# Prompt attention scores: bias rows prepared by ScalarE, masked by GpSimd, added and maximised by one VectorE instruction

### What is the reference?

```python
def fox_attend(q, k, v, cq, ck, q_pos, k_pos):
    s = jnp.einsum('bqhd,bkhd->bhqk', q, k, preferred_element_type=jnp.float32) * (HEAD_DIM ** -0.5)
    s = s + (jnp.transpose(cq, (0, 2, 1))[:, :, :, None] - jnp.transpose(ck, (0, 2, 1))[:, :, None, :])
    s = jnp.where(k_pos[None, :] <= q_pos[:, None], s, -jnp.inf)
    p = jax.nn.softmax(s, axis=-1)
    return jnp.einsum('bhqk,bkhd->bqhd', p.astype(v.dtype), v)

def fox_prompt(q, k, v, logf):
    c = jnp.cumsum(logf, axis=1)
    ...
    def block(args):
        qi, ci, i = args
        q_pos = i * Q_BLOCK + jnp.arange(Q_BLOCK)
        return fox_attend(qi, k, v, ci, c, q_pos, k_pos)
```

### What does the change do?

Before, VectorE treats a block in three instructions: it adds the query's bias and subtracts the key's (scalar_tensor_tensor, from PSUM), adds the causal mask to the last 128 columns, and reduces to the negated maximum. Now ScalarE writes the negated key row plus the query's bias into a new buffer bk (two of them), one round ahead, right after the exponentials of the round; GpSimd adds the causal mask there; VectorE adds bk to the scores in PSUM, negates the sum and takes its minimum in one tensor_tensor_reduce. The exponential takes the negated scores with scale -1. In round 4c-1 ScalarE's block_bias for block 8c waits for the cb load of the new pair of heads, which SyncE still issues at the start of its round 4c.

```diff
+        bk = [place(f"bk{n}", [P, TP], F32, at + 2 * CH)[0] for n, at in enumerate((hh_at, hl_at))]
...
             def head_cums(c):
                 if c:
-                    sp.wait_ge(s_sbr, 8 * c)
+                    sp.wait_ge(s_bk_of, 8 * c)
...
+            def block_masked(k):
+                n = (head_block(k)[1] + 1) * P
+                pool.wait_ge(s_bk_of, k + 1)
+                g.tensor_tensor(bk[k % 2][:, n - P:n], bk[k % 2][:, n - P:n], causal[:, :], ALU.add).then_inc(s_bkm, 1)
...
             bias_of_keys(0)
+            block_masked(0)
+            block_masked(1)
             for n in range(NROUND):
...
                 if n < PAIRS:
                     block_scaled(2 * n)
                     block_scaled(2 * n + 1)
+                if n + 1 < PAIRS:
+                    block_masked(2 * n + 2)
+                    block_masked(2 * n + 3)
...
                 act.wait_ge(s_sb, k + 1)
-                A(sb[:, k % 2, 0:n], sb[:, k % 2, 0:n], ACT.Exp, bias=rmax[:, r:r + 1],
+                A(sb[:, k % 2, 0:n], sb[:, k % 2, 0:n], ACT.Exp, scale=-1.0, bias=rmax[:, r:r + 1],
                   accum_out=rsum[:, r:r + 1]).then_inc(s_pe, 1)
+            def block_bias(k):
+                h, w = head_block(k)
+                n = (w + 1) * P
+                if k >= 2:
+                    act.wait_ge(s_sb, k - 1)
+                if w == 0:
+                    act.wait_ge(s_cb, 32 * (h // 2) + 32)
+                if k == 0:
+                    act.wait_ge(s_miscd, 8)
+                A(bk[k % 2][:, 0:n], cb[h % 2][:, 0:n], ACT.Identity, scale=-1.0, bias=cq[:, w * NH + h:w * NH + h + 1])\
+                 .then_inc(s_bk_of, 1)
...
+                if n == 0:
+                    block_bias(0)
+                    block_bias(1)
                 if n < PAIRS:
                     block_exp(2 * n)
                     block_exp(2 * n + 1)
+                if n + 1 < PAIRS:
+                    block_bias(2 * n + 2)
+                    block_bias(2 * n + 3)
                 if n % 2 and 3 <= n < 3 + 2 * NB:
                     batch_exps((n - 3) // 2)
...
                 dve.wait_ge(s_s, k + 1)
+                dve.wait_ge(s_bkm, k + 1)
                 if k >= 2:
                     dve.wait_ge(s_tr, k - 1)
-                if w == 0:
-                    dve.wait_ge(s_cb, 32 * (h // 2) + 32)
-                V.scalar_tensor_tensor(sb[:, k % 2, 0:n], p_bank[k % 2][:, 0:n], cq[:, w * NH + h:w * NH + h + 1],
-                                       cb[h % 2][:, 0:n], ALU.add, ALU.subtract).then_inc(s_sbr, 1)
-                dve.wait_ge(s_sbr, k + 1)
-                V.tensor_tensor(sb[:, k % 2, n - P:n], sb[:, k % 2, n - P:n], causal[:, :], ALU.add).then_inc(s_dve, 1)
-                st.tick()
-                after()
-                V.tensor_reduce(rmax[:, r:r + 1], sb[:, k % 2, 0:n], AX.X, ALU.max, negate=True).then_inc(s_sb, 1)
+                V.tensor_tensor_reduce(out=sb[:, k % 2, 0:n], in0=p_bank[k % 2][:, 0:n], in1=bk[k % 2][:, 0:n], scale=-1.0,
+                                       scalar=-MASKED, op0=ALU.add, op1=ALU.min, accum_out=rmax[:, r:r + 1])\
+                 .then_inc(s_sb, 1)
```

More of the change, by code:

```diff
@@ L355, in build @@
         s_qd = sem("q_side_by_side")
-        s_s, s_sbr, s_sb, s_pe, s_rcp = (sem(n) for n in ("p_scored", "p_read", "p_biased", "p_exp", "p_inverse"))
+        s_s, s_sb, s_pe, s_rcp = (sem(n) for n in ("p_scored", "p_biased", "p_exp", "p_inverse"))
+        s_bk_of, s_bkm = sem("block_bias"), sem("block_masked")
         s_pn, s_po, s_pod = (sem(n) for n in ("p_norm", "p_valued", "p_out"))
```

### What does the profiler show before the change?

How to read it: one execution, slowest core, us unless ns; L and a number is a source line. 1 busy time by engine, 2 the same in 40 slices (tenths; PEclk the granted TensorE clock), 3 DMA queues, 4 the chain that set the end, 5 groups by cost and what they waited for, 6 DMA issues and landing times.

```text
span 1458.5 us, 34454 instructions
## 1 busy us (share of the span) xinstructions
PE 1395.5 (96%) x13989; PEld 1303.2 (89%) x13989; DVE 721.0 (49%) x1258; ACT 488.2 (33%) x718; POOL 603.2 (41%) x337
## 2 busy tenths in 40 slices
PE   6998998988999999999999999998999999999998
PEld 5896767767899999999999998867999999999998
DVE  5646888873535444014443367667365430144411
ACT  4375333322233222312223352237433321222221
POOL 3322332322335554445543464432255554355431
PEclk9999999998999999999999999999999999999999
DMA  6417899978322322332312546642223223322122
GB/s 185 131 54 243 289 336 319 364 267 276 120 74 77 96 83 75 88 115 83 89 55 64 147 132 162 161 118 68 61 88 96 84 76 90 101 87 86 54 84 74
DMA packets 245642, 191.60 MB, mean 131 GB/s; under 512 B 11970, under 2 KB 204947, under 8 KB 245451
## 3 DMA queue, kind: packets, MB, share of 16 engines
q1 hardware_dynamic: 244273, 187.71, 42.0%
q0 software_dynamic: 656, 2.13, 0.5%
q10 hardware_dynamic: 605, 0.24, 0.1%
HBM read 173.03 MB, written 6.04 MB: 123 GB/s over the span
## 4 chain that ended last, share of the span: by engine, by line
PE 73%; DVE 3%; ACT 1%; issue 1%; POOL 1%; DMA 0%; DVEq 0%; ACTq 0%; POOLq 0%
PE banks L1823 65%; PE banks L2265 2%; PE banks L2089 1%; PE banks L1840 1%; PE banks L2211 1%; PE banks L2028 1%; DVE k_grp L1317 0%; PE banks L1970 0%; PE banks L2268 0%; POOL sb L706 0%; DMA u_sh<-u 0%; POOL u_sh L790 0%; PE banks L2217 0%; PE banks L1857 0%; PE banks L2061 0%
## 5 line engine op out<-in xcount | busy, mean ns | idle before, releaser
L685 POOL TENSOR_TENSOR w_l<-w_raw,w_h 128x1024 fp32r<-128x1024 f32 (+2 forms) x195 | 439.5, 2255 | 400.7 <-ACT w_h L835 380.7
L1823 PE MATMUL banks<-xa_h,w_h 128*128 128x272 f32 x1856 | 388.1, 290 | 4.1 <-DVE tmp L1650 3.3
L1823 PE MATMUL banks<-xa_h,w_l 128*128 128x272 f32 x1856 | 384.5, 289 | 0.0
L1823 PE MATMUL banks<-xa_l,w_h 128*128 128x272 f32 x1856 | 383.1, 288 | 0.0
L1823 PEld LDWEIGHTS banks<-xa_h,w_h 128*128 128x128 f32 x1856 | 293.0, 189 | 6.4 <-issue 5.0
L1823 PEld LDWEIGHTS banks<-xa_l,w_h 128*128 128x128 f32 x1856 | 292.3, 189 | 0.0
L1823 PEld LDWEIGHTS banks<-xa_h,w_l 128*128 128x128 f32 x1856 | 290.3, 189 | 0.0
L835 ACT ACTIVATE w_h<-w_raw 128x1024 fp32r<-128x1024 f32 (+2 forms) x193 | 185.2, 961 | 199.5 <-PE banks L1823 199.4
L1823 PE MATMUL banks<-h_h,w_h 128*128 128x272 f32 x928 | 193.5, 290 | 0.3 <-DVE x L1589 0.3
L1823 PE MATMUL banks<-h_h,w_l 128*128 128x272 f32 x928 | 192.8, 289 | 0.0
L1823 PE MATMUL banks<-h_l,w_h 128*128 128x272 f32 x928 | 192.2, 289 | 0.0
(11 more groups left out here) (301 smaller groups left out, 1667.9 us busy)
## 6 DMA issues: line engine op xcount, KB each, us to landing
w_raw<-in_w_up SPq DMA_DIRECT2D x88, 512.0 KB, 3.7
k_grp<-in_cache_k SPq DMA_DIRECT2D x128, 256.0 KB, 4.5
v_pg<-in_cache_v SPq DMA_DIRECT2D x120, 256.0 KB, 4.8
w_raw<-in_w_in SPq DMA_DIRECT2D x24, 512.0 KB, 6.4
w_raw<-in_w_down SPq DMA_DIRECT2D x32, 384.0 KB, 3.3
w_raw<-in_w_pw SPq DMA_DIRECT2D x24, 512.0 KB, 4.1
w_raw<-in_w_down SPq DMA_DIRECT2D x32, 320.0 KB, 3.2
w_raw<-in_w_out SPq DMA_DIRECT2D x8, 512.0 KB, 6.2
```

The source lines that it names most:

```text
L685: g.tensor_tensor(w_l[:, slot, 0:n], w_raw[:, slot, 0:n], w_h[:, slot, 0:n].bitcast(F32), ALU.subtract).then_inc(s_lo, 1)
L1823: ins = mm(out[:, half, 0:HT], w, v[:, half * HT:(half + 1) * HT], start=first and t == 0 and n == 0, stop=last and t == phase.tiles - 1 a ...
```

### How long did it take before?

| what | value |
|---|---|
| median of 3 runs | 1461.29 us (1457.95 to 1469.23) |
| profiled execution: its span | 1458.5 us |
| PE busy over the span | 1395.5 us (96%) |
| DVE, ACT, POOL busy over the span | 721.0, 488.2, 603.2 us |
| rounds 0 to 15 in the trace (first bias to last) | about 130 to 333 us |
| window 200 to 250 us: PE, DVE, ACT, POOL busy | 43.27, 42.80, 14.55, 13.39 us |
| window 250 to 300 us: PE, DVE, ACT, POOL busy | 48.87, 43.12, 17.81, 15.91 us |
| granted TensorE clock in these two windows | 0.93, 1.00 |

### What happened to the run time?

New time over old: 1.0118, so slower.

The changed kernel took 1478.53 us (median of 4 runs, 1476.91 to 1480.28) against 1459.62 us of the kernel before: a ratio of 1.0118, 95% interval 1.0081 to 1.0154, so it is slower by 17 us. A later comparison with more runs (10 against 19) gave 1.0087, interval 1.0056 to 1.0118, which is 13 us. A ratio is taken over all runs of both kernels, each comparison with its own runs of the kernel before, so it isn't the quotient of the two medians: these lie 18.9 us apart in the first comparison and 10.4 us in the second (1473.6 and 1463.2 us). The profiled execution spans 1475.2 us against 1458.5 us.

What follows compares the result with a forecast made beforehand. The prediction took TensorE and VectorE to share the limit in the rounds, and TensorE alone to bound the kernel after them. It summed 1461.3 - 12 (returned saving) + 21 (three stalls) = 1470 us, range 1455 to 1484 us.

Steps and rivals of the forecast that it cites:

- TensorE and VectorE share the limit of the rounds: In the rounds, from 200 to 300 us, each is busy 43 to 49 of every 50 us.
- VectorE loses about 25 us of work: In the rounds VectorE drops 32 mask additions of 0.292 us and 32 maxima of 0.486 us, about 25 us.
- Half of that, 12 us, comes back: In the rounds TensorE, nearly full itself, can take only half of VectorE's 25 us: 12 us gained.
- Three stalls at the new pairs of heads, 7 us each: In rounds 3, 7 and 11 ScalarE's bias waits for the cb load, delaying the page-score copy: about 7 us each.
- The 21 us for the stalls: Total loss claimed for the three waits on the cb load in the rounds: about 7 us in three places, 21 us.
- The sum: Whole kernel: 1461.3 us, less 12 us gained, plus 21 us of stalls, gives 1470 us.
- Likeliest within 1%: Whole kernel: chance 0.62 within 1% of before, 0.30 slower by over 1%, 0.08 faster by over 1%.
- The strongest other side: VectorE limits every round, its 25 us all return, shorter rounds absorb half the stalls: about 1447 us; no separate chance given.

### Why the time came out as it did, and where the prediction stood

The main cause of the loss is one wait. In rounds 3, 7 and 11 ScalarE now needs cb of the next pair of heads, the cumulated forget values, which SyncE still loads a round later, behind value pages that wait for TensorE. ScalarE stands still for 29.8 us in three pieces, and the copy of the page scores behind it makes TensorE wait 22.6 us where it waited 2.8 us. With the load alone moved a round earlier the changed kernel took 1451.9 us, a ratio of 0.9923 to the kernel before; with the wait alone put into the kernel before, and none of the new work, it took 1484.4 us, 1.0155. Most of it goes through the copy of the page scores: with only the batch's exponentials moved ahead of the wait, VectorE's wait for them fell from 25.8 to 0.4 us, and the rounds ended only 4.5 us sooner.

Point by point:

- TensorE and VectorE share the limit of the rounds: right. From the copy of the page scores of round 0 to that of round 15 TensorE was busy 179.75 of 198.60 us before, and VectorE 167.38 us.
- VectorE loses about 25 us of work: right. It did 143.46 us in the same stretch with the early load, 23.9 us less.
- Half of that, 12 us, comes back, since TensorE is nearly full: right in its reason, a little small. With the load early the rounds end 15.3 us sooner (362.6 against 377.9 us), and the whole kernel gains 11 us by its ratio. Of the 15.3 us, 10.1 us lie between the copies of the page scores of rounds 0 and 15; the tables of stretches below show why it isn't 24 us there. From the copy of round 15 to the end of the rounds another 5.9 us go (53.75 against 47.89 us; the copy of round 0 came 0.6 us later): 2.7 us of TensorE's busy time (45.42 against 42.74 us, at a granted clock of 0.90 and 0.96), which the prediction did not have, and 3.2 us of its idle time.
- Three stalls at the new pairs of heads, 7 us each: right in place and mechanism, and TensorE's three waits for the copy came to 5.7, 6.8 and 7.2 us. The prediction's own figures, 237 against 229.06 us, would have given 8 us each and 24 us in all. The prediction put the copy of the page scores of round 8 near 237 us instead of 229 us; it came at 240.6 us, in a trace in which the load was also issued later, at 232.1 instead of 227.6 us.
- The 21 us for the stalls is the term that was mis-sized. It measured 25.6 us at the end of the rounds, between the changed kernel and the one with the early load. The 21 us counted only standing still, and TensorE's idle time was 21.5 us longer; what was left out is its slower clock behind each stall, 4.3 us more busy time for the same matmuls.
- The sum: forecast 9 us slower, 1470 us. The rounds lose 9.3 to 10.3 us in the two pairs of traces. That this is so near the 9 us is luck in part: the gain was undersized by 3.3 us and the stalls by 4.6 us, and the two offset each other. The whole kernel loses more, 17 us by the ratio of the first comparison and 13 us by that of the second. Of the 16.7 us between the two first traces 7.4 us lie in the convolution stage of layer 1 (129.6 and 137.0 us), which the change doesn't touch and which took 137.2 us in a second trace of the unchanged kernel. In the second pair of traces the stage goes the other way (137.2 and 134.0 us), and the spans differ by only 4.6 us. So the stage can shift a single execution by up to 7.6 us, which the prediction did not consider; how much of the miss of the medians (8.5 us in the first comparison, 3.6 us in the second) it makes up is not shown.
- Likeliest within 1%: not borne out by the first comparison (1.2% slower, interval from 0.8 to 1.5%), and on the border in the second (0.9%, interval from 0.6 to 1.2%).
- The strongest other side, 1447 us with all of VectorE's saving returned: it didn't come about, since the stalls weren't absorbed and, even without them, the rounds gained 15.3 and not 25 us. With the early load 1451.9 us were reached, still short of it.

The same span of rounds in the kernel before, from the copy of round 0 to that of round 15 (sum of the busy us of each engine over its stretches):

```profile
sum 198.60, PE 179.75 PEld 137.92 DVE 167.38 ACT 67.73 POOL 63.72; mean PE 44.94 PEld 34.48 DVE 41.85 ACT 16.93 POOL 15.93
```

The stretches from round 0 to round 15, cut at the copies of rounds 4, 8 and 12 (us in the stretch, busy us and instructions of each engine, granted clock, share of the DMA engines, GB/s), of the changed kernel with the early load:

```profile
126.17:174.29 48.12, 44.34 (x762) 34.20 (x760) 31.98 (x59) 22.93 (x55) 23.75 (x26) 0.96 0.95 319
174.29:225.35 51.06, 49.92 (x1055) 38.82 (x1055) 41.37 (x74) 21.95 (x51) 20.09 (x21) 1.00 0.98 346
225.35:277.21 51.86, 49.17 (x1033) 37.60 (x1033) 41.16 (x77) 21.12 (x49) 19.29 (x21) 0.97 0.99 354
277.21:314.71 37.50, 35.76 (x783) 27.07 (x784) 28.95 (x60) 14.41 (x36) 13.05 (x15) 1.00 0.96 343
sum 188.54, PE 179.19 PEld 137.68 DVE 143.46 ACT 80.41 POOL 76.17; mean PE 44.80 PEld 34.42 DVE 35.86 ACT 20.10 POOL 19.04
```

TensorE is busy 179.19 of 188.54 us here, 95%. It had been idle for 18.85 us in these rounds before and is idle for 9.35 us now: VectorE's 23.9 us could buy only what TensorE had idle, and bought half of it, 9.5 us, here.

The same rounds of the changed kernel behind the copy of round 3, with each border round (3 to 4, 7 to 8, 11 to 12) as a stretch of its own; the sum is from round 0:

```profile
...
159.16:179.37 20.21, 14.64 (x224) 11.72 (x224) 8.27 (x17) 6.13 (x13) 5.58 (x6) 0.93 0.89 314
179.37:221.48 42.11, 39.97 (x789) 30.55 (x790) 35.95 (x61) 15.99 (x37) 16.34 (x16) 0.91 0.80 267
221.48:240.62 19.14, 13.38 (x264) 10.10 (x264) 8.13 (x16) 6.04 (x14) 5.07 (x5) 0.93 1.01 378
240.62:279.94 39.32, 35.44 (x767) 27.09 (x768) 33.55 (x63) 15.15 (x36) 14.52 (x15) 0.95 0.83 287
279.94:300.41 20.47, 13.77 (x264) 10.18 (x264) 7.20 (x13) 6.04 (x13) 5.08 (x5) 0.89 0.96 353
300.41:340.11 39.70, 36.84 (x767) 27.46 (x768) 30.63 (x63) 14.39 (x36) 14.40 (x15) 0.93 0.77 263
sum 214.34, PE 183.53 PEld 139.36 DVE 145.51 ACT 80.72 POOL 76.89; mean PE 26.22 PEld 19.91 DVE 20.79 ACT 11.53 POOL 10.98
```

The three border rounds take 20.21, 19.14 and 20.47 us; with the early load they take 14.28, 12.06 and 12.93 us, 20.6 us less in all. Over all these rounds the difference is 214.34 - 188.54 = 25.8 us. TensorE's idle time holds 21.5 us of it (30.81 against 9.35 us), and 4.3 us are busy time (183.53 against 179.19 us) for the same matmuls (3627 and 3633 records). What differs for them in the rows is the clock: the stretches behind the border rounds of the changed kernel have a granted clock of 0.91, 0.95 and 0.93, and the four stretches with the early load 0.96 to 1.00. Where TensorE resumes after the stalls of the changed kernel the granted clock is at or near half, the lower of its two levels (1.2 of 2.4 GHz); with the early load it stays at full in the same part of round 8. Two windows of the changed kernel, across the end of its first and second stall, then one with the early load:

```profile
178.00:182.00 4.00, 1.55 (x7) 1.55 (x8) 3.56 (x3) 3.35 (x5) 2.78 (x3) 0.50 0.11 40
...
241.00:245.00 4.00, 3.31 (x24) 2.91 (x24) 3.96 (x7) 1.62 (x3) 2.02 (x1) 0.54 0.00 0
```

```profile
226.00:230.00 4.00, 3.88 (x68) 3.01 (x68) 3.96 (x7) 1.91 (x5) 0.64 (x1) 1.00 1.05 399
```

The eight transposes of s_t that end the second stall took 1.97 us in the changed kernel, and 1.04 us at the same place in the kernel before. The Trainium skill, "TensorE: Matmul & The Clock Gate", section "What's actually happening", says that the throttled clock of 1.2 GHz is the default state and that activity releases it. The trace agrees: the granted clock is 0.50 and 0.54 at the end of stalls of 5.7 and 6.8 us, and 1.00 where the stall was taken out.

### What carries over to other kernels?

When work moves to another engine and a round ahead, move the loads that feed it ahead as well, and read from the issuing queue's own list when they can be issued: here moving one load by a round made 1.2% of loss into 0.8% of gain. An engine with spare time still passes a wait on to everything behind it in its list, so look at what stands behind a new wait before counting the moved work as free. The saving on a busy engine returns only as far as its partner had idle time, and a stall of TensorE costs its length plus the slower clock behind it, here 21.5 us and 4.3 us.

### What did the runs show of the hardware that was not expected?

The convolution stage of layer 1 took 129.6 us in one execution of the kernel before and 137.2 us in another. Some VectorE instructions last several times as long as their like while GpSimd has work of its own: up to 2.5 us in the first of these executions, up to 7.58 us in the second. From the timeline of the changed kernel (first trace) and then of the kernel before (first trace), the same place:

```profile
865.80 0.72 DVE L1789 SCALAR_TENSOR_TENSOR tmp<-u,params,tmp 128x486 f32<-128x486 f32 x1
866.43 7.58 DVE L1789 SCALAR_TENSOR_TENSOR sg<-u,params,sg 128x485 f32<-128x485 f32 x1
...
866.88 1.93 POOL L790 TENSOR_TENSOR w_sh<-every,tap_sh 128x1024 f32<-128x1024 f32 x1
...
868.76 4.72 POOL L687 TENSOR_TENSOR w_l<-w_raw,w_h 128x1024 fp32r<-128x1024 f32 x2
```

```profile
856.35 0.72 DVE L1762 SCALAR_TENSOR_TENSOR sg<-u,params,sg 128x485 f32<-128x485 f32 x1
...
856.79 3.94 POOL L777 TENSOR_TENSOR w_sh<-every,tap_sh 128x1024 f32<-128x1024 f32 x1
...
856.98 0.71 DVE L1762 SCALAR_TENSOR_TENSOR tmp<-u,params,tmp 128x484 f32<-128x484 f32 x1
```

In the first, VectorE's instruction starts 0.45 us ahead of GpSimd's and ends, 7.58 us later, only after GpSimd's three are through (873.5 us); in the second, GpSimd's instruction takes 3.94 us instead of 1.93 us and VectorE's keep their 0.72 us. So it looks as if one of the two engines is held while the other works. Which one isn't set by the edit: the second trace of the kernel before has the same 7.58 us in VectorE, from 855.25 us, and 1.93 us in GpSimd, from 855.70 us. The lengths aren't two fixed ones either: a second trace of the changed kernel has the 7.58 us too, but its stage took 134.0 us. There a pair of VectorE instructions of 2.85 and 2.4 us comes once, where the first trace of the changed kernel has six such pairs, and the additions into ssum took 0.85 us each (median) instead of 1.94 us. The Trainium skill, "GPSIMD Engine Reference", section "1. Specifications", says that GpSimd shares its interfaces to the on-chip memory with VectorE and contends with VectorE instructions that have two inputs there or run in a mode that uses two ports. Both traces agree with that, since these instructions of VectorE read u and a running sum from there; which side is held (7.58 us of VectorE, or 3.94 us of GpSimd) is what differed. No run here isolated the cause. For reading times it means that 7 us of this kernel, 0.5%, can lie in a stage that an edit never touched, which here only a second trace of the unchanged kernel showed.
